# The causal-attention mixer of layer 1: two heads side by side in 16 steps, values and gating made transposed, dense projection pieces between the steps

## The edit

The 32 units become 16 steps: the row block is outermost, and a step handles two heads, one in each half of the 128 partitions, so that the score products contract over 64 partitions and the zero-padded copies of the queries are gone. The exponentials are divided by the row sums before they are transposed, and the values products have the values as the stationary operand and give the result transposed, the two heads in the two halves of the columns of the array. The gating of the gMLP is made transposed too, for two groups at a time, with its bias added by a product; u is projected transposed. So the eight blocks of transposes of the result go. The projection order is k, q, g, u, v. Of v only the first row block is projected before the steps; the other three are done in halves in steps 0 to 5, the gating in steps 6, 7, 12 and 13, and the attention's half of the output projection for row blocks 0 to 2 in steps 8 to 11, 14 and 15 (added into the residual by VectorE of its own). After the steps come the other half for these row blocks and the whole of row block 3. The squares of q and k move from GpSimd to ScalarE, and the load of w_s is issued before the projections' copies.

The diff, cut to its core (layer 2 only gets new names of buffers and semaphores):

```diff
-        zq = area(0, 8).rearrange("p (t d) -> p t d", t=NT)
-        zk = area(8, 16).rearrange("p (t d) -> p t d", t=NT)
-        ws_raw = area(16, 20).rearrange("p (g s) -> p g s", g=HEADS)
-        qT = [area(k, k + 8).rearrange("p (j s) -> p j s", j=4) for k in (20, 8)]
-        kT = area(28, 36).rearrange("p (j s) -> p j s", j=4)
-        zv = area(36, 44).rearrange("p (t d) -> p t d", t=NT)
-        zu = area(44, 52).rearrange("p (t d) -> p t d", t=NT)
-        zg = area(52, 60).rearrange("p (t d) -> p t d", t=NT)
-        yb = zq
-        yT = [area(k, k + 16).rearrange("p (c s) -> p c s", c=KC) for k in (20, 32)]
+        zk, zq = (area(k, k + 8).rearrange("p (t d) -> p t d", t=NT) for k in (16, 24))
+        kT = area(0, 8).rearrange("p (j s) -> p j s", j=4)
+        zv = area(8, 16).rearrange("p (t d) -> p t d", t=NT)
+        eb0 = area(16, 24).rearrange("p (b e s) -> p b e s", b=2, e=2)
+        pt0 = area(24, 32).rearrange("p (b e s) -> p b e s", b=2, e=2)
+        yT = area(32, 48).rearrange("p (c s) -> p c s", c=KC)
+        qT = yT[:, 4:8, :]
+        qk_sq = area(48, 56).rearrange("p (t d) -> p t d", t=NT)
+        zg = area(48, 56).rearrange("p (t d) -> p t d", t=NT)
+        ws_raw = area(56, 60).rearrange("p (g s) -> p g s", g=HEADS)
+        wsT = ws_raw
         aflat = aT[:, :, :].rearrange("p c s -> p (c s)")
-        wsT = aflat[:, 0:1024].rearrange("p (g s) -> p g s", g=HEADS)
-        ebuf = aflat[:, 1024:2048].rearrange("p (b s) -> p b s", b=2)
-        ptbuf = aflat[:, 2048:3072].rearrange("p (b s) -> p b s", b=2)
+        zq1 = area(0, 8).rearrange("p (t d) -> p t d", t=NT)
...
-        EVEN_COLS = (1536, 1024, 2048, 512, 0)
+        EVEN_COLS = (1536, 1024, 512, 0, 2048)
...
-        UNITS = [(hd, i) for hd in range(HEADS) for i in range(NT)]
...
-        class Attention:
...
+            if l == 0:
+                dve.wait_ge(out_half, 6)
...
             n0 = first[f"out{l}"]
             for c in range(c0, c1):
-                last = pe.matmul(PS[:, OUT_BANK[l][t] + n, :], yT[l][:, c, P * t:P * (t + 1)],
+                last = pe.matmul(PS[:, OUT_BANK[l][t] + n, :], yT[:, c, P * t:P * (t + 1)],
                                  slot(n0 + 2 * n + c // 4, 4)[:, c % 4, :],
-                                 start=(c == 0), stop=(c == KC - 1))
-            if c1 == KC:
+                                 start=(c == 0), stop=(c == (KC if l else c1) - 1))
+            if c1 == KC or l == 0:
                 last.then_inc(proj_done, 1)
...
+        def z_pe(pe, b, t, bank, c0=0, c1=KC):
+            n0 = first["even_in"] + 2 * ZB.index(b)
+            for c in range(c0, c1):
+                last = pe.matmul(PS[:, bank, :], aT[:, c, P * t:P * (t + 1)], slot(n0 + c // 4, 4)[:, c % 4, :],
+                                 start=(c == 0), stop=(c == KC - 1))
+            if c1 == KC:
+                last.then_inc(z_done, 1)
+        def u_pe(pe, j):
+            n0 = first["even_in"] + 2 * ZB.index("u")
+            pe.wait_ge(z_copied, 2 * NT + j + 1)
+            for c in range(KC):
+                last = pe.matmul(PS[:, j, :], slot(n0 + c // 4, 4)[:, c % 4, P * j:P * (j + 1)], aT[:, c, :],
+                                 start=(c == 0), stop=(c == KC - 1))
+            last.then_inc(u_done, 1)
+        ZB = ("k", "q", "g", "u", "v")
+        def qk_turn_pe(pe, x):
+            pe.wait_ge(qk_normed, x + 1)
+            for j in range(4):
+                if x:
+                    pe.wait_ge(qk_copied, j + 1)
+                else:
+                    pe.wait_ge(f_abs, 1)
+                    pe.wait_ge(taps_copied, 1)
+                for t in range(NT):
+                    last = pe.transpose(PS[:, 4 + j, P * t:P * (t + 1)], (zk, zq)[x][:, t, P * j:P * (j + 1)],
+                                        ident[:, :])
+                last.then_inc(qk_turned, 1)
+        STEPS0 = 4 * NT
+        def causal_len(s):
+            return P * (s // 4 + 1)
+        def causal_scores_pe(pe, s):
+            i, c, n = s // 4, s % 4, causal_len(s)
+            if s >= 2:
+                pe.wait_ge(att_exped, s - 1)
+            for e in range(2):
+                pe.matmul(PS[:, 2 * (s % 2) + e, 0:n], pick[:, 2 * c + e, :], decay[:, 0:n], start=True, stop=False)
+                pe.matmul(PS[:, 2 * (s % 2) + e, n - P:n], ident_b[:, :], mask[:, P:2 * P], start=False, stop=False)
+            for e in range(2):
+                half = slice(DH * e, DH * (e + 1))
+                last = pe.matmul(PS[:, 2 * (s % 2) + e, 0:n], qT[half, c, P * i:P * (i + 1)], kT[half, c, 0:n],
+                                 start=False, stop=True)
+            last.then_inc(att_scored, 1)
+        def causal_turn_pe(pe, s):
+            pe.wait_ge(att_scaled, s + 1)
+            if s >= 1:
+                pe.wait_ge(pt_act, s)
+                pe.wait_ge(pt_dve, s)
+            for e in range(2):
+                for k in range(s // 4 + 1):
+                    last = pe.transpose(PS[:, 4 + e, P * k:P * (k + 1)], eb0[:, s % 2, e, P * k:P * (k + 1)], ident[:, :])
+            last.then_inc(att_turned, 1)
+        def causal_values_pe(pe, s):
+            i, c = s // 4, s % 4
+            pe.wait_ge(pt_act, s + 1)
+            pe.wait_ge(pt_dve, s + 1)
+            if c == 0:
+                pe.wait_ge(z_copied, 3 * NT + i + 1)
+                if i >= 1:
+                    pe.wait_ge(att_written, i)
+            for k in range(i + 1):
+                for e in range(2):
+                    last = pe.matmul(PS[DH * e:DH * (e + 1), 6, P * c:P * (c + 1)],
+                                     zv[:, k, P * c + DH * e:P * c + DH * (e + 1)],
+                                     pt0[:, s % 2, e, P * k:P * (k + 1)], start=(k == 0), stop=(k == i))
+            last.then_inc(att_summed, 1)
+        def mix_pe(pe, j):
+            if j == 0:
+                pe.wait_ge(z_copied, 4 * NT)
+                pe.wait_ge(ws_masked, 1)
+                pe.wait_ge(g_normed, 1)
+                pe.wait_ge(u_copied, 4)
+            elif j == 2:
+                pe.wait_ge(out_half, 4)
+            else:
+                pe.wait_ge(ya_done, j)
+            for e in range(2):
+                g = 2 * j + e
+                pe.matmul(PS[DH * e:DH * (e + 1), 7, :].rearrange("p (t s) -> p t s", t=NT),
+                          ident[BS:BS + GMLP, BS + g:BS + g + 1].to_broadcast([GMLP, DH]),
+                          rows[BS:BS + GMLP, :].unsqueeze(1).to_broadcast([GMLP, NT, P]), start=True, stop=False)
+            for t in range(NT):
+                for e in range(2):
+                    g = 2 * j + e
+                    last = pe.matmul(PS[DH * e:DH * (e + 1), 7, P * t:P * (t + 1)], zg[:, t, DH * g:DH * (g + 1)],
+                                     wsT[:, g, :], start=False, stop=(t == NT - 1))
+            last.then_inc(g_mixed, 1)
+        def out_values_pe(pe, t, n):
+            n0 = first["out0"]
+            if t == 0 and n == 0:
+                pe.wait_ge(ya_done, 2)
+            elif t == 2 and n == 0:
+                pe.wait_ge(ya_done, 4)
+            else:
+                pe.wait_ge(out_half, 2 * t + n)
+            if n == 0:
+                pe.wait_ge(att_written, t + 1)
+            landed(pe, n0 + 2 * n + 1)
+            for c in range(4, KC):
+                last = pe.matmul(PS[:, 7, :], yT[:, c, P * t:P * (t + 1)], slot(n0 + 2 * n + 1, 4)[:, c % 4, :],
+                                 start=(c == 4), stop=(c == KC - 1))
+            last.then_inc(proj_done, 1)
+        OUT_STEPS = {8: (0, 0), 9: (0, 1), 10: (1, 0), 11: (1, 1), 14: (2, 0), 15: (2, 1)}
+        MIX_STEPS = {6: 0, 7: 1, 12: 2, 13: 3}
-            for b in range(5):
+            for b in range(3):
...
+                    z_pe(pe, ZB[b], t, m % 4)
...
+            qk_turn_pe(pe, 0)
+            for x in range(2):
+                landed(pe, n0 + 6 + x)
+            u_pe(pe, 0)
+            u_pe(pe, 1)
+            qk_turn_pe(pe, 1)
+            u_pe(pe, 2)
+            u_pe(pe, 3)
             pe.wait_ge(ws_loaded, 16)
-            pe.wait_ge(qk_copied, 12)
+            pe.wait_ge(qk_copied, 6)
             for g in range(HEADS):
-                last = pe.transpose(PS[:, 6 + g // 4, P * (g % 4):P * (g % 4 + 1)], ws_raw[:, g, :],
+                last = pe.transpose(PS[:, 4 + g // 4, P * (g % 4):P * (g % 4 + 1)], ws_raw[:, g, :],
                                     ident[:, :])
             last.then_inc(ws_turned, 1)
-            pe.wait_ge(z_copied, 5 * NT)
+            for x in range(2):
+                landed(pe, n0 + 8 + x)
+            pe.wait_ge(qk_copied, 8)
+            z_pe(pe, "v", 0, 7)
             pe.wait_ge(decay_ready, 1)
-            pe.wait_ge(q_padded, 2)
+            pe.wait_ge(u_copied, 2)
+            causal_scores_pe(pe, 0)
+            pe.wait_ge(u_copied, 4)
             pe.wait_ge(ws_copied, 1)
-            att.pe(pe)
-            pe.wait_ge(ws_masked, 1)
-            pe.wait_ge(g_normed, 1)
```

(195 more changed lines are left out.)

124 lines of the change are left out of this document (50 added, 74 removed).

## The computation

```python
a = rmsnorm(h, norm_mix[0])
z = a @ even_w_in                      # (512, 2568): u, v_gmlp | q, k, v | f
# mixer A, gMLP: 8 groups x 64, chunks of 128
z_a = gelu(z_a); u, v = halves(z_a); v = layernorm(v, ln_g, ln_b)
mixed = einsum('gts,bcsgd->bctgd', tril(w_s), v) + b_s.T[..., None]
y_a = u * mixed
# mixer B, forgetting attention: 8 heads x 64, causal over 512
q = rmsnorm(q, q_g); k = rmsnorm(k, k_g)
c = cumsum(log_sigmoid(f + b_f))
s = q @ k.T * Dh**-0.5 + c_q[:, None] - c_k[None, :]
y_b = softmax(where(causal, s, -inf)) @ v
h = h + concat(y_a, y_b) @ even_w_out
# then: rmsnorm, mixture of experts (32 experts), per-layer embedding gate; then layer 2
```

## Baseline

| stretch of the span, us | what runs | PE busy us | DVE | ACT | granted TensorE clock | share of DMA time |
|---|---|---|---|---|---|---|
| 79 to 134 | projections v and g | 55.00 | 17.40 | 11.06 | 1.00 | 0.13 |
| 134 to 160 | turning q and k, projection u | 26.00 | 12.13 | 2.34 | 1.00 | 0.22 |
| 168 to 255 | attention, gating, first part of the output projection | 81.26 | 48.61 | 26.71 | 0.96 | 0.07 |
| 262 to 300 | output projection | 38.00 | 10.49 | 6.22 | 0.96 | 0.33 |
| 350 to 400 | experts of layer 1 | 48.17 | 14.73 | 3.67 | 1.00 | 1.00 |

### Its profile

One profiled execution on the slowest core, in us unless ns is written; L12 is line 12 of the kernel. 1 busy time (PEld: TensorE's weight loads), 2 busy tenths in 40 slices (PEclk: granted clock), 3 DMA queues, 4 the chain that ended last, 5 costly groups with the idle time before them and its releaser, 6 DMA issues.

```text
span 1224.3 us, 14350 instructions
## 1 busy us (share of the span) xinstructions
PE 1102.6 (90%) x5662; PEld 600.8 (49%) x5662; DVE 361.8 (30%) x788; ACT 227.6 (19%) x522; POOL 129.3 (11%) x153
## 2 busy tenths in 40 slices
PE   6999999999899887788998999999989987778798
PEld 3434457646655544443444644344665544444343
DVE  2022337513542111111432313323363221111241
ACT  3111033212100000002333122332210000000230
POOL 9210030000121111100000000100011111110000
PEclk9999989999999999998999999999999999999899
DMA  9921110005799999995813221700669999999611
GB/s 294 293 86 69 69 69 1 1 17 213 265 391 417 421 420 420 419 413 224 300 44 137 103 83 40 195 1 18 228 263 396 421 421 421 421 420 412 233 53 52
DMA packets 66075, 280.50 MB, mean 229 GB/s; under 512 B 11193, under 2 KB 14505, under 8 KB 40425
## 3 DMA queue, kind: packets, MB, share of 16 engines
q1 hardware_dynamic: 51320, 247.80, 52.1%
q0 software_dynamic: 10304, 17.86, 4.1%
q10 hardware_dynamic: 4400, 14.16, 3.1%
HBM read 272.37 MB, written 24.18 MB: 242 GB/s over the span
## 4 chain that ended last, share of the span: by engine, by line
PE 67%; DMA 24%; DVE 4%; ACT 2%; issue 2%; POOL 1%; SPq 0%; ACTq 0%; POOLq 0%; DVEq 0%
DMA ring<-in_moe_w_up_dram 22%; PE psum_banks L657 11%; PE psum_banks L1522 10%; PE psum_banks L560 9%; PE psum_banks L1836 9%; PE psum_banks L889 5%; PE psum_banks L1548 4%; PE psum_banks L881 4%; PE psum_banks L900 2%; PE psum_banks L542 2%; PE psum_banks L1814 2%; PE psum_banks L324 1%; DMA y_rows<-work,y_row 1%; PE psum_banks L349 1%; PE psum_banks L1290 1%
## 5 line engine op out<-in xcount | busy, mean ns | idle before, releaser
L1522 PE MATMUL psum_banks<-ring,work 128*64 128x256 f32 x1952 | 231.0, 389 | 52.2 <-DMA ring<-in_moe_w_up_dram 35.8
L1522 PEld LDWEIGHTS psum_banks<-ring,work 128*64 128x64 f32 x1952 | 156.0, 140 | 133.6 <-issue 74.1
L657 PE MATMUL psum_banks<-ring,aT 128*128 128x512 f32 x320 | 138.3, 593 | 0.1
L1548 PE MATMUL psum_banks<-ring,work 128*64 128x512 f32 x512 | 118.5, 605 | 5.4 <-DMA ring<-in_moe_w_down_dram 2.2
L560 PE MATMUL psum_banks<-ring,work 128*128 128x512 f32 x256 | 114.7, 608 | 1.5 <-ACT work L1091 0.8
L1836 PE MATMUL psum_banks<-ring,aT 128*128 128x512 f32 x256 | 111.3, 593 | 2.9 <-ACT aT L441 2.9
L657 PEld LDWEIGHTS psum_banks<-ring,aT 128*128 128x128 f32 x320 | 60.4, 190 | 75.4 <-issue 75.4
L1565 DVE TENSOR_TENSOR work<-work,psum_banks 128x256 f32<-128x256 f32 x32 | 13.5, 421 | 241.1 <-ACT work L1584 241.0
L1484 POOL DMA_INDIRECT aT<-x_rows,x_row x32 | 32.8, 1025 | 483.8 <-DVE y_row L1459 266.2
L560 PEld LDWEIGHTS psum_banks<-ring,work 128*128 128x128 f32 x256 | 49.4, 195 | 62.6 <-issue 61.7
L1836 PEld LDWEIGHTS psum_banks<-ring,aT 128*128 128x128 f32 x256 | 48.0, 190 | 60.7 <-issue 60.7
(11 more groups left out here) (284 smaller groups left out, 1085.3 us busy)
## 6 DMA issues: line engine op xcount, KB each, us to landing
ring<-in_moe_w_down_dram SPq DMA_DIRECT2D x64, 1024.0 KB, 24.3
ring<-in_moe_w_up_dram SPq DMA_DIRECT2D x62, 1024.0 KB, 24.2
ring<-in_moe_w_gate_dram SPq DMA_DIRECT2D x60, 1024.0 KB, 24.7
ring<-in_even_w_in_dram SPq DMA_DIRECT2D x10, 1024.0 KB, 18.4
ring<-in_ple_w_gate_dram SPq DMA_DIRECT2D x8, 1024.0 KB, 22.3
work<-y_rows ACTq DMA_DIRECT2D x8, 1024.0 KB, 4.8
ring<-in_odd_w_in_dram SPq DMA_DIRECT2D x7, 1024.0 KB, 12.1
ring<-in_even_w_out_dram SPq DMA_DIRECT2D x4, 1024.0 KB, 11.9
```

The source lines that it names most:

```text
L657: last = pe.matmul(PS[:, m % 4, :], aT[:, c, P * t:P * (t + 1)], slot(n0 + 2 * b + c // 4, 4)[:, c % 4, :], start=(c == 0), stop=(c == KC ...
L1522: last = pe.matmul(PS[CAP * e:CAP * (e + 1), 4, FE * part:FE * (part + 1)], xT[:, q, c, CAP * e:CAP * (e + 1)], weights(l, it, q, 2 * part ...
L1548: last = pe.matmul(PS[CAP * e:CAP * (e + 1), 6 + n, :], hidT[:, q, f, CAP * e:CAP * (e + 1)], weights(l, it, q, 4 + e)[:, f, HALF * n:HALF ...
```

## On the chip

The kernel now needs 1.6% less time.

The changed kernel takes 1204.37 us (median of 4 runs, 1201.15 to 1206.59) against 1223.09 us: 18.7 us less, a ratio of 0.9836 with a 95% interval of 0.9818 to 0.9855. Its profiled execution took 1204.46 us (span 1202.7 us), against 1226.05 us in the profile of before, so the two traces differ by some 3 us more than the medians do.

What follows compares the result with a forecast made beforehand. TensorE was taken to bound the mixer before and after. Attention products 40 us, gating 11 and start 4 sum to 55 us in place of 71.5, 16 us less, so 1207 us was predicted, range 1197 to 1219 us.

Steps and rivals of the forecast that it cites:

- TensorE bounds the mixer before and after: Mixer, input to output projection: TensorE is the limit in both kernels; its small products and their waits take 71.5 us before.
- 40 us for the attention's products: Attention steps, four per row block: scores with decay and mask 19.5 us, transposes 10.3 us, values 10 us.
- 11 us for the gating: Gating with its bias product, done four times at about 2.7 us each.
- 4 us for the start: First attention step: nothing dense over its chain of maximum, table load, exponential and scaling, about 4 us.
- its own prices a step: Row blocks 1 to 4: scores 0.65, 1.0, 1.4, 1.8 us; transposes 0.13 us each; values 0.25 us per key block.
- 3.4 us of dense work: Later attention steps: this plus values and scores lies over a chain of nearly 4 us, so TensorE should hardly wait.
- The way to the other side: Scores, values, gating: halves don't overlap for products of 128 columns and gating, some 20 us more, about 1227 us.
- The experts' weight stream: After the mixer: starts when the output projection frees its slots, so moves forward by the same time, 16 us.

## Review

### Why the prediction was right

**Main cause.** The change is 18.7 us faster (1223.09 to 1204.37 us) because products of two heads, or of two gating groups, that each use half of TensorE's array run at the same time when they alternate, and because dense work between the attention steps keeps TensorE from waiting and from half clock while they do. With nothing changed but the order, so that the two halves' products no longer alternate, the kernel took 1227.84 us, 23.5 us more and 0.4% slower than the kernel before. That kernel has every other part of the change, so without the overlap they bring nothing together. In its trace one head's score product over 384 columns takes 0.84 us, and in the changed kernel's the pair of them takes 0.84 to 0.85 us. The Trainium skill, "TensorE: Matmul & The Clock Gate", section "The mechanism" of the part on packing small matmuls, states that matmuls start and end strictly in program order, and that tiles of the array at different positions overlap. By that rule, order decides, and the run with the other order agrees for scores and gating; for values of one or two key blocks the order changed nothing (0.59 us for eight instructions at two key blocks in both), and why is open.

**What bounds it.** The prediction said that TensorE bounds the mixer before and after. Before, the attention's small products with their waits, the gating and the transposes of the mixer's result took 71.5 us on TensorE, and only 7.6 of them were waits. After, it waits once in the 16 attention steps, 2.1 us at the start, and from 155 us to the end of the steps its granted clock is 1.00. So waits are at most 5.5 us of what this stage gained, and the rest is shorter products.

**The sum.** The prediction added 40 us for the attention's products, 11 us for the gating and 4 us for the start to 55 us in place of 71.5, 16 us less. Term by term: the products took 40.0 us, 18.3 for the scores, 11.2 for the transposes and 10.5 for the values, which had been put at 19.5, 10.3 and 10 (its own prices a step give 19.4 and 10.4 for the first two). The start took 3.5 us. The gating took 8.1 us (1.00 us for the biases and 1.02 for the products, four times), as its chunk products overlap as well as its biases do; the price of 2.7 us a gating had no row behind it, and this term was the one that was off by most. A term was missing: behind the start the clock fell, and the first dense piece took 5.13 us in place of 3.44, 1.7 us. Sum 53.3 us, 18.2 less than 71.5. When the output pieces of the first three row blocks are done the kernel is only 16.9 us ahead. Of the 1.4 us between, 0.9 to 1.0 had been lost before the steps (the projection of g starts at 79.73 in place of 78.78 us). That loss is no part of the change: in the reordered kernel, which has the same code up to there, the stages ahead of the steps run 0.84 us earlier than in the changed one. The other 0.5 us are the transposes of the gating's weights, 0.87 us, which stood in the wait ahead of the attention before and stand ahead of the steps now, less 0.4 us that turning q and k became shorter. So the 16 us came out nearly right because a gating that was priced 2.9 us too high and two losses without a term, 1.7 and 1.4 us, nearly cancel, and that is luck.

**From 16.9 to 18.7 us.** Eight projection products at the end of the stage took 8.55 us before and 6.96 us after, as the trace of before has them partly at the lower clock (granted clock 0.83 from 291 to 301 us): another 1.6 us, for which the prediction had no term. Whether they belong to the change is not shown. The same place of layer 2, whose work is the same in all kernels, took 8.66 us in the trace of before, 8.66 us in one trace of a varied form of the changed kernel and 6.96 us in the others, so there the clock comes and goes between executions.

**What the moved pieces are for.** The prediction said that in the later steps 3.4 us of dense work, values and scores lie over a chain of nearly 4 us, so TensorE hardly waits. That held. It had no term for what these pieces do to the clock. With the same instructions but no dense piece or gating between the steps, the kernel took 1234.40 us, 30 us more: 13.1 us of waits and about 17 us of products that last longer. Some 15 of the 17 are the clock (an estimate from the durations in the trace): the granted clock fell to 0.50 to 0.56 from 175 to 195 us, in the steps of the first two row blocks, and again in the gatings behind the steps, where eight products took 1.91 in place of 1.02 us. The Trainium skill, "TensorE: Matmul & The Clock Gate", section "What's actually happening", states that the clock is either 2.4 or 1.2 GHz by how busy the engine has lately been. The two levels agree with the durations here, but a high busy share did not bring the upper one. With both edits together (halves apart and nothing dense between the steps) TensorE ran at 0.50 from 175 to 255 us, though 89 to 92% busy and never idle over 1.0 us in the steps up to there, and again from 285 to 295 us, busy all the time, and the kernel took 1287.69 us. Filler products in the waits made it 26 us faster (1261.58 us), with a granted clock of 1.00 from 195 to 255 us; in the traces some 3 us of that come ahead of the steps, where the two don't differ. So overlap alone, or dense work alone, is not the change: each of the two, taken back, undoes more than the whole gain.

**The way to the other side.** It was that the halves do not overlap, with some 20 us more and a time of about 1227 us. The kernel with the halves' products apart measured 1227.84 us, and its steps took 22.2 us more. The size was right. Its parts were not as reckoned ahead of that run: the values, put at 8.6 us more, took 2.2 more, while the scores (8 reckoned, 12.2 measured) and the gatings (5.6 reckoned, 8.1 measured) changed more.

**Downstream.** The experts' weight stream was said to move forward by the same time. The first load into a slot that the output projection frees is issued at 269.21 us in place of 286.09, 16.9 us earlier. The first expert product of layer 1 comes 18.5 us earlier and the end of its experts 18.9 us earlier, so nothing is given back. The traces show another 3 us in layer 2, but there the same code ran at a granted clock of 0.91 before and 1.00 after in one stretch, and the profiled execution of before, 1226.05 us, was 3 us above its median. I take that for a difference of executions and not of kernels.

What stays open is why the clock falls in some stretches and not in others that are hardly busier; the runs show when it fell, not the rule. What the transposed values and gating bring by themselves was not measured either.

### What to carry to other kernels

Where a product contracts over 64 partitions or has 64 columns of output, issue the two halves' products in alternation: price a pair as one product, and read from the trace whether the four instructions of a pair take as long as the two of one product. Put dense work over the chain of each attention step, and count it not only by the waits it covers (13 us here) but also by the products around it that would run at half clock (some 15 us here). When two edits that each slow TensorE down are combined, look at the granted clock before adding their costs: 23 and 30 us became 83.

### What the runs showed of the hardware

- With the halves apart and nothing dense between the steps TensorE stayed at the lower clock with a busy share of 89 to 92% and single waits of at most 1.0 us, for 80 us in a row. A high busy share is no sign of a full clock: at half clock the products last longer and fill the waits.
- The clock can fall, and stay down, where TensorE has no wait at all. With the gatings put behind the steps, the biases of the first took 1.00 us and those of the next three 1.90 us, with no wait among them; with the halves apart as well, the granted clock was 0.50 from 285 to 295 us with TensorE busy all the time.
- The order of the value products, which use half of the columns each, hardly mattered at one or two key blocks (0.59 us both ways at two) and did at four (1.02 us alternating, 1.51 us apart). Apart, the score products, which use half of the rows each, took twice their time, and so did the gating products, which use half of the columns (2.02 us for a pair of groups alternating, 4.04 us apart).
- Transposes follow the clock: eight took 1.02 us at the full clock (kernel after) and 1.91 us at the lower one (both edits at once).
